# Dummy products ahead of one modulation seam, and a limit of two slabs in flight for the own gates' weights

## What was changed

Ahead of step 3 TensorE now waits for the sixth and for the seventh of the eight blocks of the second quarter, and after each it makes three 128x128 products of the identity with itself, into unused columns of the modulation's bank. `warm` takes a bank and writes other columns than before. SyncE waits, before it issues any of slabs 6 to 17, until the slab two before it has landed.

```diff
+                    if len(RING) + 2 <= g < MG_SLAB[MERGE_ORDER[0], 0] + len(RING):
+                        sp.wait_ge(s_place_landed[slab_place[g - 2]], slab_count[g - 2])
                     for at, src in SLABS[g]:
                         sp.dma_start(slab(g)[:, at], src).then_inc(s_place_landed[slab_place[g]], 16)
...
-            def warm(count):
+            def warm(count, b=6):
                 for _ in range(count):
-                    mm(bank[6][:, 0:P], ident, ident, start=True, stop=True)
+                    mm(bank[b][:, P:2 * P], ident, ident, start=True, stop=True)
...
+                    if z == 3:
+                        for k in (6, 7):
+                            pe.wait_ge(s_mod_acc, KT - ON_PE + k)
+                            warm(3, MOD_BANK)
                     if z % 4 == 3 and q + 1 < QUARTERS:
                         modulation(q + 1)
```

## The computation

```python
mod = cond @ w_mod[l] + b_mod[l]
shift, scale, gate = jnp.split(mod, 3, -1)
hn = _rmsnorm(h, norm_g[l]) * (1.0 + scale[:, None, :]) + shift[:, None, :]
u = hn @ w_in[l]
(ar, ak, av, aw, aa, ag, bq, bf, bi, bg, cq, ck, cv, cg, dx, dg, mg) = jnp.split(u, split_at, -1)
...
merged = sum(merge_gates[:, :, b_i] * (branches[b_i] @ w_branch[l, b_i]) for b_i in range(N_BRANCH))
h = h + gate[:, None, :] * (merged @ w_out[l])
```

## The kernel as it stood

| what | value |
|---|---|
| median of three runs | 469.29 us (466.39 to 474.62) |
| profiled execution | 469.28 us; span of its slowest core (core 4) 467.4 us |
| spans of cores 0 to 7 | 466.6, 465.4, 466.0, 461.5, 467.4, 460.6, 465.6, 459.5 us |
| busy in core 4 | PE 436.1 us (93%), DVE 301.4 (64%), ACT 166.8 (36%), POOL 58.2 (12%) |
| chain that ended last | PE 79%, DVE 6%, ACT 6%, issue 3%, DMA 3%, SPq 2% |
| VectorE's modulation sum, line 1589 | 752 ns each, 25 of them |
| instruction queue q8 | 40 packets, 0.66 MB |

### Its profile

One profiled execution on the slowest core, in us unless ns is written; L12 is line 12 of the kernel. 1 busy time (PEld: TensorE's weight loads), 2 busy tenths in 40 slices (PEclk: granted clock), 3 DMA queues, 4 the chain that ended last, 5 costly groups with the idle time before them and its releaser, 6 DMA issues.

```text
span 467.4 us, 11614 instructions; the slowest of 8 cores (459.5 to 467.4 us)
## 1 busy us (share of the span) xinstructions
PE 436.1 (93%) x5058; PEld 294.6 (63%) x5058; DVE 301.4 (64%) x606; ACT 166.8 (36%) x294; POOL 58.2 (12%) x46
## 2 busy tenths in 40 slices
PE   5888999999999999989989999999999899969884
PEld 5886778888567678867636575556745455535444
DVE  0779872999997996963364665447366355556834
ACT  4833556112713556431203324163241250501212
POOL 0000020176242154611000000000000000000000
PEclk9999999999999999999979999999999899997999
DMA  8988951011104011160492656674155345495321
GB/s 219 308 269 212 295 147 43 0 47 45 46 22 135 24 45 46 47 159 3 116 274 55 212 148 218 183 223 140 48 154 165 99 131 166 121 299 187 90 91 45
DMA packets 37747, 61.64 MB, mean 132 GB/s; under 512 B 3520, under 2 KB 26304, under 8 KB 37696
## 3 DMA queue, kind: packets, MB, share of 16 engines
q1 hardware_dynamic: 36112, 55.59, 41.0%
q10 hardware_dynamic: 1584, 5.31, 3.6%
HBM read 60.36 MB, written 0.52 MB: 130 GB/s over the span
## 4 chain that ended last, share of the span: by engine, by line
PE 79%; DVE 6%; ACT 6%; issue 3%; DMA 3%; SPq 2%; DVEq 0%; ACTq 0%
PE bank L566 23%; PE bank L800 13%; PE bank L815 3%; PE bank L1222 3%; DMA slots<-in_w_mod 3%; PE bank L1070 3%; PE bank L1056 3%; PE bank L612 2%; DVE slots L1589 2%; PE bank L621 2%; PE bank L616 2%; PE bank L729 2%; PE bank L740 2%; PE bank L731 2%; PE bank L714 2%
## 5 line engine op out<-in xcount | busy, mean ns | idle before, releaser
L800 PE MATMUL bank<-slots,hn_own 128*128 128x512 f32 x128 | 70.3, 644 | 0.9 <-ACT merge_sig L1370 0.9
L566 PE MATMUL bank<-hn_hi,w_hi 128*128 128x512 f32 x160 | 65.8, 411 | 0.0
L566 PE MATMUL bank<-hn_hi,w_lo 128*128 128x512 f32 x160 | 63.3, 396 | 0.0
L566 PE MATMUL bank<-hn_lo,w_hi 128*128 128x512 f32 x160 | 63.3, 396 | 0.0
L541 POOL CAST w_hi<-w_raw 128x512 fp32r<-128x512 f32 x20 | 19.6, 978 | 152.6 <-PE bank L566 87.3
L1319 ACT ACTIVATE slots<-bank 128x512 f32<-128x512 f32 x20 | 12.0, 598 | 68.1 <-PE bank L566 68.1
L566 PEld LDWEIGHTS bank<-hn_hi,w_hi 128*128 128x128 f32 x160 | 30.0, 188 | 8.6 <-issue 1.5
L543 POOL TENSOR_TENSOR w_lo<-w_raw,w_hi 128x512 fp32r<-128x512 f32 x20 | 34.7, 1734 | 1.6
L566 PEld LDWEIGHTS bank<-hn_lo,w_hi 128*128 128x128 f32 x160 | 30.1, 188 | 7.3 <-issue 0.7
L566 PEld LDWEIGHTS bank<-hn_hi,w_lo 128*128 128x128 f32 x160 | 30.1, 188 | 7.2
L1526 ACT ACTIVATE slots<-stage,tab 128x128 f32<-128x128 f32 x16 | 5.6, 394 | 79.3 <-DVE stage L2119 79.3
(11 more groups left out here) (320 smaller groups left out, 838.8 us busy)
## 6 DMA issues: line engine op xcount, KB each, us to landing
slots<-in_w_in SPq DMA_DIRECT2D x32, 512.0 KB, 4.1
slots<-in_w_mod SPq DMA_DIRECT2D x32, 256.0 KB, 7.4
w_raw<-in_w_in SPq DMA_DIRECT2D x20, 256.0 KB, 2.9
slots<-in_x SPq DMA_DIRECT2D x9, 512.0 KB, 10.0
slots<-in_w_branch SPq DMA_DIRECT2D x8, 512.0 KB, 4.0
slots<-in_w_out SPq DMA_DIRECT2D x8, 512.0 KB, 7.2
w_raw<-in_w_in SPq DMA_DIRECT2D x4, 512.0 KB, 9.2
slots<-in_w_in SPq DMA_DIRECT2D x16, 128.0 KB, 4.0
```

Source lines behind the costliest of these rows:

```text
L566: last = mm(bank[banks[n]][:, :], w[p][:, k4, :], h[:, k, n * HALF:(n + 1) * HALF], start=(p == 0 and k4 == 0 and q == 0), stop=(p == 1 an ...
L800: last = mm(bank[n][:, :], hn_own[:, k, 1:], w[:, n * HALF:(n + 1) * HALF], start=(k == 0), stop=(k == KT - 1))
```

## Forecast, written ahead of the run

The prediction took TensorE to bound both places, busy 93% of the profiled core's span. It summed 469.3 - 1 - 3 = 465.3 us, range 460.5 to 470, with 0.91 for within 2%.

## Timing with the edit

Faster: a run takes 1.2% less time than it did.

The changed kernel took 463.02 us (median of 9 runs, 461.61 to 466.46) against 469.19 us (9 runs, 466.39 to 474.62) for the kernel before on the same chip: 6.2 us less, a ratio of 0.9884 with a 95% interval of 0.985 to 0.9918. The profiled execution took 462.93 us; the spans of its cores are 453.6, 457.4, 457.8, 460.8, 455.7, 459.1, 461.0 and 458.6 us.

A forecast was written before the change was run, and what follows sets the result against it.

The forecast's parts named there:

- the first seam: TensorE's wait of 1.76 us ahead of the second quarter's modulation products: dummies holding the clock gain up to 1.7 us, counted 1.
- the second: Where six slabs are issued back to back from 226.6 us: idle time and clock loss together 5 us, gain expected 3 us.
- an idle time halved and a clock loss partly gone: Behind the slab issues: of 2.28 us idle and about 2.7 us clock loss on TensorE, a gain of 3 us.
- two slabs in flight would still keep the DMA engines mostly busy: During the slab issues: the limit shortens the queue but leaves the DMA engines mostly busy, so the gain is only 3 us.
- later issue starves nobody: Slab loads: the fifth lands near 232 us and is read at 244 us, so the slabs have time; no cost.
- That instructions arrive late behind the slabs: During the slab issues: TensorE's 2.28 us without a visible releaser was taken for its instructions arriving late.
- they might move refills into worse places: Added instructions shifting TensorE's instruction refills: part of the strongest case against the forecast, for about 471 us.
- 1.7 us, the clock loss times the window: Ahead of and in the second quarter's modulation, 45 to 52 us: clock averaging 0.76 costs about 0.24 x 7 = 1.7 us.
- The row that it took for six dummies: Profile row read as six dummies in 0.92 us, so three take some 0.46 us, within VectorE's 0.75 us, delaying nothing.
- no long one follows: TensorE's path behind both places: no long wait follows, so both gains, 1 and 3 us, count in full.
- The way to the other side: Engines stay as full with two slabs in flight, refills wait as long or move worse: about 471 us; over 2% slower 0.03.

## Review

### Why the prediction was right, and where a step of it missed

The forecast of 465.3 us, in a range of 460.5 to 470, held the measured 463.02 us, and the direction was right. Its sum was 1 us from the first seam, TensorE's wait ahead of the second quarter's modulation, and 3 us from the second, the own gates' stretch (from the end of the history's projection to the first product for the receptance), where the slabs are held back. One gain was not in it, so that the time fell into the range is in part luck.

**The main cause is the limit on the slabs**, by the stretches of the traces: the own gates' stretch fell from 30.2 to 26.4 us between the two kernels, the largest part of the gain. On the other chip it took 26.9 us with the limit alone and 26.5 us with the limit and six more dummies in the opening, but 29.8 us with the seam's dummies alone and 28.3 us with the opening's alone: 2.4 us less in the mean with the limit. Over both chips 16 of 24 cores without the limit took more than 28.4 us for it, and none of 24 with the limit. The whole time with the limit alone, 476.23 us against 479.04 us for the kernel before on that chip, points the same way but lies within the spread of the runs. Forecast was an idle time halved and a clock loss partly gone, for 3 us. The idle time fell by more, from a mean of 2.7 us over the eight cores to 0.6 us in the changed kernel, and the granted clock behind it (238 to 244 us) was 0.50 to 0.74 in seven of eight cores before and 0.98 to 1.00 in all after; only core 6 still showed 0.61, from 234 to 238 us. The step that two slabs in flight would still keep the DMA engines mostly busy was too gloomy: their share from 234 to 238 us fell from 0.95 to 1.00 before to 0.55 to 0.82, and the median landing of a slab's transfer in core 4 from 5.7 to 3.1 us. The fifth slab, forecast to land near 232 us, had landed at 229.8 us in core 4 before, so that later issue starves nobody held with more room than thought.

**That instructions arrive late behind the slabs** was an assumption, and the traces bear it out from two sides. The gap stands at a count of instructions: twelve product records put ahead of it, at the seam or in the opening, move it twelve products up, and without the limit it can stay long (up to 4.8 us with the dummies alone). In all six kernels every gap of 0.5 us or more without a releaser, 93 of them, has 3,003, 5,307, 7,867 or 9,659 of TensorE's records ahead of it, whole multiples of 256 apart. And its length goes with the slabs in flight: on the other chip its mean over the eight cores was 2.4 and 1.7 us in the two kernels without the limit, 0.8 and 0.5 us in the two with it. The transfer that served it is not seen singly; the profile only has the instruction queue's 40 packets of together 0.66 MB. The Trainium skill (Runtime: NRT & Kernel Launch, Instruction fetch mechanics) states that a sequencer fetches its instructions by its own DMA queue in blocks of 16 KiB, and that crossing a block is mostly hidden. The packets agree in size, 0.66 MB / 40 = 16.5 KB; "mostly hidden" fits most of the 40 blocks, but not this stretch, where a crossing cost up to 4.8 us, and there the measurement decides.

**What the sum lacked is the shift.** The added instructions had been named as a danger, that they might move refills into worse places; here they moved one into a better one. Six dummy products in the opening alone, which fill no seam, took 477.2 us against 479.04 us, and the merge gates' stretch fell from 128.7 to 126.6 us, since an idle time of 1.1 to 2.1 us in a run of small products there (line 871), in all eight cores before, was gone. On the other chip itself the merge gates took 128.3 us with the limit alone and 126.6 to 126.9 us in the three kernels with added products. By the stretches it accounts for some 2 us, and it is a by-product: it came just as well with the six products in the opening. Why the gap vanishes when it falls twelve products earlier in that run is not shown. Which of limit and shift is worth more in the whole time is not settled by the runs of the other chip.

**The first seam was priced too simply.** The mechanism held: with dummies the clock stayed full behind the seam in all of cores 0 to 5 of both kernels that have them, without them it fell in 12 of the 18 that idled 1.7 us or more. But 1.7 us, the clock loss times the window, is no gain of that size, because TensorE waits for ScalarE 4.44 us behind the modulation: the 1.17 us that a core at full clock waits there are slack for a slower one. Between the two profiles the first products' stretch shrank by 1.2 us, on the other chip it was 0 to 0.3 us shorter with the dummies at the seam than without; the forecast 1 us lies between. On that chip a core whose clock fell took 0.9 us longer than one that idled as long and kept it, so the 1 us was about right for such a core; the filling's share of the slowest core's time is not settled. Two readings of the forecast were wrong here. The row that it took for six dummies holds six records, and each product makes two: three dummies took 0.92 us, not 0.46 us, and in the seam 0.86 us, longer than VectorE's row of 0.75 us. That the six still fitted into the wait of 1.76 us is luck, and in two cores that came later they did not: there the modulation started 0.85 and 1.0 us after VectorE's last sum. And the path had a wait behind it, the one for ScalarE, though the forecast said that no long one follows.

The way to the other side, 471 us with the engines as full as before, did not come: from 234 to 238 us the DMA engines were busy for at most 0.82 once a slab waited for the landing of the second before it.

### What to carry to other kernels

Idle time without a visible releaser, in a run of many small instructions while bulk transfers fill the DMA engines, is worth a test in two parts: add some harmless instructions early and see whether the gap moves by as many, and hold the bulk transfers to what their reader needs next. Once a gap is known to stand at a count of instructions, any edit that adds instructions ahead of it may change timing far behind it, so a kernel that only carries the same number of added instructions belongs beside each experiment. Price a clock loss only up to the next wait on another engine.

### What the runs showed of the hardware

Slabs can cost TensorE time long before it reads them: 16 issues in 8.4 us, with the DMA engines at 1.00, went with a TensorE that stood for 2.28 us in core 4 and with a clock of 0.55 for the 6 us from 238 us on, although the first product with one of these slabs started only at 244.2 us. With them spread over 12.6 us this core shows no such gap and no fall of the clock.

A gap of the same kind as short as 1.24 us could still be followed by the half clock: in the kernel after, core 6 alone shows it. Its windows of PE:

```profile
45.00:52.00 7.00, 5.82 (x26) 1.00 0.93 278
228.00:234.00 6.00, 4.84 (x114) 1.00 0.85 218
234.00:238.00 4.00, 3.92 (x49) 0.61 0.80 205
238.00:244.00 6.00, 6.00 (x160) 0.98 0.73 184
```

Cores 2 and 7 had gaps of 1.27 and 1.28 us at the same place and kept their clock at 1.00, so the length of the gap alone does not decide it here.
